# A new order of turns, weighings, copies and exponentials in the second attention

**Profiler page.** One profiled execution on the slowest core, in us unless ns is written; L12 is line 12 of the kernel. 1 busy time (PEld: TensorE's weight loads), 2 busy tenths in 40 slices (PEclk: granted clock), 3 DMA queues, 4 the chain that ended last, 5 costly groups with the idle time before them and its releaser, 6 DMA issues. The chain is left out here.

```text
span 3335.2 us, 42714 instructions
## 1 busy us (share of the span) xinstructions
PE 2935.3 (88%) x17246; PEld 1884.4 (56%) x17246; DVE 1278.9 (38%) x2472; ACT 818.3 (25%) x1394; POOL 304.7 (9%) x441
## 2 busy tenths in 40 slices
PE   5999989888989999997999999888988996877783
PEld 3888657657853333336877878445656883332231
DVE  4321078765731111116365212454554453111113
ACT  5211045543200000004355111333333310000000
POOL 0210000001000000002000000220001101111113
PEclk8999989988999999998999999999998998998897
DMA  7222199052379999996311312200004439999997
GB/s 278 56 79 75 53 395 355 1 178 97 117 318 379 402 403 388 402 380 226 96 38 38 108 60 89 73 8 7 1 1 146 167 107 409 420 421 421 418 414 303
DMA packets 204885, 694.49 MB, mean 208 GB/s; under 512 B 32003, under 2 KB 80054, under 8 KB 154790
## 3 DMA queue, kind: packets, MB, share of 16 engines
q1 hardware_dynamic: 164662, 587.48, 45.4%
q0 software_dynamic: 27520, 75.53, 6.0%
q10 hardware_dynamic: 12528, 29.01, 2.2%
HBM read 579.03 MB, written 138.07 MB: 215 GB/s over the span
## 5 line engine op out<-in xcount | busy, mean ns | idle before, releaser
L2900 PE MATMUL exp_ps_g<-exp_gu,exp_xT 128*64 128x512 f32 x992 | 256.1, 675 | 87.9 <-DMA exp_gu<-in_exp_w 82.7
L2539 PE MATMUL exp_ps_g<-exp_raw,exp_xT 128*32 128x512 f32 x2256 | 313.8, 593 | 8.6 <-ACT exp_xT L2613 8.6
L2900 PEld LDWEIGHTS exp_ps_g<-exp_gu,exp_xT 128*64 128x64 f32 x992 | 84.4, 154 | 239.8 <-issue 203.2
L2539 PEld LDWEIGHTS exp_ps_g<-exp_raw,exp_xT 128*32 128x32 f32 x2256 | 99.6, 110 | 156.0 <-issue 144.0
L731 PE MATMUL inproj_ps<-inproj_w_low,h1T_high 128*128 128x512 f32 (+1 forms) x448 | 176.7, 394 | 1.1 <-DVE inproj_w_low L435 1.1
L732 PE MATMUL inproj_ps<-inproj_w_high,h1T_low 128*128 128x512 f32 (+1 forms) x448 | 176.1, 393 | 0.0
L733 PE MATMUL inproj_ps<-inproj_w_high,h1T_high 128*128 128x512 f32 (+1 forms) x448 | 174.5, 389 | 0.0
L2539 PE MATMUL exp_ps_g<-exp_lent,exp_xT 128*32 128x512 f32 x816 | 168.3, 593 | 3.6 <-ACT exp_xT L2613 3.6
L2562 PE MATMUL exp_ps_y<-exp_raw,exp_hT 128*32 128x512 f32 x1152 | 159.1, 592 | 1.3 <-DVE exp_hT L2665 1.3
L2658 DVE TENSOR_TENSOR exp_h<-exp_sg,exp_ps_g 128x512 f32<-128x512 f32 x24 | 26.2, 1093 | 339.5 <-ACT exp_sg L2619 339.5
L3065 DVE TENSOR_TENSOR exp_h<-exp_sg,exp_ps_g 128x256 f32<-128x256 f32 x32 | 19.6, 611 | 337.8 <-ACT exp_sg L2994 337.8
(11 more groups left out here) (573 smaller groups left out, 6098.4 us busy)
## 6 DMA issues: line engine op xcount, KB each, us to landing
exp_gu<-in_exp_w SPq DMA_DIRECT2D x62, 2048.0 KB, 28.1
exp_dn<-in_exp_w SPq DMA_DIRECT2D x32, 2048.0 KB, 27.1
exp_raw<-in_expert_w_down SPq DMA_DIRECT2D x48, 1024.0 KB, 15.3
exp_raw<-in_expert_w_gate SPq DMA_DIRECT2D x47, 1024.0 KB, 14.7
exp_raw<-in_expert_w_up SPq DMA_DIRECT2D x47, 1024.0 KB, 14.5
scratch_y<-da_zero SPq DMA_DIRECT2D x1, 32768.0 KB, 149.2
scratch_y<-da_zero SPq DMA_DIRECT2D x1, 24576.0 KB, 67.7
exp_lent<-in_expert_w_gate SPq DMA_DIRECT2D x17, 1024.0 KB, 17.2
```

The lines of the kernel that those rows point to most:

```text
L2539: last = nc.tensor.matmul(ps_g[lane, z], xT[:, n % 2, k, lane], weights.ring(of_lane[l])[:, j * F:(j + 1) * F], start=(k == 0), stop=(k == ...
L2900: last = nc.tensor.matmul(ps_g[side(e)], xT[:, m.par, k, side(e)], gu[:, m.buf, :, e, k, :], start=(k == 0), stop=(k == KD - 1))
```

**Starting point.**

| | before |
|---|---|
| time, median of 3 runs | 3332.55 us |
| profiled execution's span | 3335.2 us |
| TensorE busy, over the whole span | 2935.3 us (88%) |
| VectorE busy | 1278.9 us (38%) |
| ScalarE busy | 818.3 us (25%) |
| mean granted TensorE clock | 0.949 |

**Task.**

```python
scale = QK_DIM ** -0.5
for s0 in range(0, S, Q_BLOCK):
    e = s0 + Q_BLOCK
    s = jnp.einsum("bqhd,bkhd->bhqk", q[:, s0:e], k[:, :e]).astype(jnp.float32) * scale
    mask = jnp.arange(e)[None, :] <= (s0 + jnp.arange(Q_BLOCK))[:, None]
    p = jax.nn.softmax(jnp.where(mask, s, -jnp.inf), axis=-1).astype(v.dtype)
    outs.append(jnp.einsum("bhqk,bkhd->bqhd", p, v[:, :e]))
```

**Change tried.** On TensorE the turn comes two units behind the scores instead of four, and the weighing stays four behind. One pass of the loop is now: plain scores n, plain scores n + 1, rotated scores, weighing n - 4, turn n - 2, weighing n - 3, turn n - 1. ScalarE takes the exponential of n first; with five or more key blocks the copy of unit n - 2 stands between the two exponentials, with four or fewer behind both. VectorE takes both maxima first, then copies and divisions in turn. Instructions and shapes are the same.

```diff
--- before.py
+++ after.py
@@ -4027,7 +4027,7 @@
 def mla_attention(core, name, qnT, knT, qrT, krT, v, rq, o_pair, next_slab):
 
     nc = core.nc
-    LAG, HELD = 4, 4
+    TURN_LAG, WEIGH_LAG, HELD = 2, 4, 4
     H = MLA_H
     units = [(qt, h) for qt in reversed(range(TT)) for h in range(H)]
 
@@ -4107,19 +4107,16 @@
                                                     start=(c == 0), stop=(c == qt))
                     last.then_inc(o_done, 1)
 
-                for n in range(0, len(units) + LAG, 2):
-                    if n >= LAG:
-                        turn(n - LAG)
+                for n in range(0, len(units) + WEIGH_LAG, 2):
                     if n < len(units):
                         plain_scores(n)
-                    if n >= LAG:
-                        weigh(n - LAG)
-                        turn(n - LAG + 1)
-                    if n < len(units):
                         plain_scores(n + 1)
                         turned_scores(n)
-                    if n >= LAG:
-                        weigh(n - LAG + 1)
+                    for m in range(2):
+                        if n >= WEIGH_LAG:
+                            weigh(n - WEIGH_LAG + m)
+                        if TURN_LAG <= n < len(units) + TURN_LAG:
+                            turn(n - TURN_LAG + m)
 
             def copy_turned(eng, copy, which, n):
                 for g in range(first_group[n], first_group[n + 1]):
@@ -4150,15 +4147,21 @@
                         act.wait_ge(o_done, n + 1)
                         nc.scalar.copy(high[:, h - 3:h + 1, qt * P:(qt + 1) * P], ps_o[:, h - 3:h + 1]).then_inc(o_high, 1)
 
-                for n in range(0, len(units) + LAG + 2, 2):
-                    if LAG <= n < len(units) + LAG:
-                        for m in range(2):
-                            copy_turned(act, nc.scalar.copy, 0, n - LAG + m)
-                    if n > LAG:
-                        keep_high(n - LAG - 1)
+                for n in range(0, len(units) + WEIGH_LAG, 2):
+                    turning = TURN_LAG <= n < len(units) + TURN_LAG
+                    banks_shared = turning and units[n - TURN_LAG][0] >= 4
                     if n < len(units):
-                        for m in range(2):
-                            exponential(n + m)
+                        exponential(n)
+                    if banks_shared:
+                        copy_turned(act, nc.scalar.copy, 0, n - TURN_LAG)
+                    if n < len(units):
+                        exponential(n + 1)
+                    if turning and not banks_shared:
+                        copy_turned(act, nc.scalar.copy, 0, n - TURN_LAG)
+                    if turning:
+                        copy_turned(act, nc.scalar.copy, 0, n - TURN_LAG + 1)
+                    if n >= WEIGH_LAG:
+                        keep_high(n - WEIGH_LAG + 1)
                     if n == len(units):
                         next_slab.split_high(act)
 
@@ -4192,19 +4195,19 @@
                     ch.link(V.reduce_max(st[:, b, 0:1], ps[:, n % 2, 0:(qt + 1) * P], AX_X))
                     V.scalar_tensor_tensor(st[:, b, 1:2], st[:, b, 0:1], -1.0, rq[:, qt, h:h + 1], ALU.mult, ALU.mult).then_inc(nb_ready, 1)
 
-                for n in range(0, len(units) + LAG + 2, 2):
-                    for m in range(2):
-                        if LAG <= n < len(units) + LAG:
-                            copy_turned(dve, V.tensor_copy, 1, n - LAG + m)
-                        if 2 <= n < len(units) + 2:
-                            divide(n - 2 + m)
+                for n in range(0, len(units) + WEIGH_LAG, 2):
                     if n < len(units):
                         for m in range(2):
                             maximum(n + m)
+                    for m in range(2):
+                        if TURN_LAG <= n < len(units) + TURN_LAG:
+                            copy_turned(dve, V.tensor_copy, 1, n - TURN_LAG + m)
+                        if n < len(units):
+                            divide(n + m)
+                    if n >= WEIGH_LAG:
+                        keep_low(n - WEIGH_LAG + 1)
                     if n == len(units):
                         next_slab.split_low(dve)
-                    if n > LAG:
-                        keep_low(n - LAG - 1)
                 dve.wait_ge(o_read, 2 * TT)
 
 
```

**Effect.** Change in run time: -1.2%.

The kernel after the change takes 3298.28 us, median of four runs (3292.90 to 3306.89), against 3335.22 us for the kernel before in four runs (3331.74 to 3340.77; its first three had the median 3332.55). The ratio is 0.9882, with a 95% interval of 0.9867 to 0.9896: 36.9 us less between the medians, about 39 us by the ratio, twice what was forecast. The profiled span went from 3335.2 to 3293.6 us at a mean granted clock of 0.951.

The account below looks back on a forecast made before the run. The prediction took TensorE to bound the second attention, busy 225.84 of 264 us; gains of about 16 us (middle), 2 (last stages) and 1 (filling and draining) gave 3332.5 - 19 = 3313.5 us, between 3306 and 3325.

Parts of the forecast that it names:

- about 19 us of idle time: TensorE in the second attention: about 16 us from the middle, 2 from the last 40 us, 1 from filling and draining.
- Both mechanisms: TensorE's idle time before matmuls: 20.0 us ended with an exponential, 15.1 us with ScalarE's copy; both waits to go.
- The middle stages: The 200 us between the first 24 and last 40 us of the attention: about 16 of 20.2 us idle go.
- a cover of 4.3 us: Three key blocks: two weighings of 1.16, two turns of 0.60, a plain score of about 0.8 us outlast the exponential.
- The last stages: Last 40 us of the attention, one or two key blocks left: of 12.4 us idle, 2 us go.
- filling and draining: Pipeline fill, the first 24 us with 5.6 us idle, and drain of the attention: together 1 us gained.
- The way to end slower: ScalarE's copy between the exponentials waits for a turn, nothing is gained: near 3356 us; slower had chance 0.06.
- That all of it reaches the end: Behind the attention: DMA moves almost nothing in it, so later stages start earlier by the whole 19 us.

**Why the prediction was right in its cause and wrong in its size.**

The forecast was 3313.5 us, between 3306 and 3325, by removing about 19 us of idle time; measured were 3298.28 us, 37 to 39 us less than before.

**Main cause.** The attention is bound by TensorE, which stopped again and again for other engines. The new order takes 47 of 63 stops away, and the attention, from its first plain scores to the last part of its output, shrank from 262.4 to 222.7 us, 39.7 less. Two mechanisms share this. Weighings no longer wait for the copy of their own turn: with that alone, by a third buffer in the kernel before, the attention shrank by 24.2 us. And two weighings and two turns, instead of one of each, lie over maximum and exponential before the next plain scores: with the change in all else but this double cover, the attention was 12.8 us longer than after it. The remaining 2.7 us is the difference between those two kernels with single cover (238.2 and 235.5 us); their idle time and stops are the same within 0.5 us and one stop, and what differs is the clock, at half for 9.6 us of busy time in one and 3.7 in the other. Both mechanisms were forecast.

**The step that failed: only recorded idle time was taken as what can be won.** The forecast counted the time in which no matmul was recorded and took the busy time as fixed. Idle time in the windows fell from 38.2 to 13.6 us, 24.6 us; busy time fell as well, from 225.8 to 210.4 us, with the same matmuls. Even of idle time it took too little, 19 us where the stops of TensorE hold 24.8 less. And two terms were missing:

- A stop costs more than its row says. Two plain matmuls recorded with 0.91 us let the next matmul start 0.75 us after their own start if nothing holds it; at a stop the last 0.16 us is bare. With the third buffer alone a step with a wait of 0.54 us shortened by 0.70. The stops fell from 63 to 16, which is 7.5 us at 0.16. The Trainium skill, "TensorE: Matmul & The Clock Gate", section "Step-by-step: what each phase is for", says that the drain of one matmul overlaps the fill of the next, and its section "Single matmul latency" gives, for a single bf16 matmul, a constant part of about 166 ns at full clock; the 0.16 us measured here on f32 matmuls agrees.
- The clock. In the kernel before, TensorE ran at half clock (1.2 GHz) for the last 14.1 us of the attention, behind some 10 us in which it was busy for two thirds of the time with no single wait over 0.9 us; after the change only for the last 1.6 us. Both kernels have two more such stretches of 3.4 us each while the pipeline fills. The rows of before, first the 10 us and then the three stretches at half clock:

```profile
2500.00:2509.70 9.70, 6.38 (x45) 4.99 (x44) 5.79 (x24) 4.28 (x15) 0.00 (x0) 0.99 0.00 0
2270.51:2273.93 3.42, 3.42 (x5) 1.35 (x4) 1.56 (x3) 1.10 (x2) 0.00 (x0) 0.50 0.02 5
2280.75:2284.17 3.42, 3.42 (x6) 1.36 (x6) 1.44 (x4) 1.77 (x3) 0.00 (x0) 0.50 0.00 0
2509.45:2523.56 14.11, 10.17 (x37) 6.71 (x35) 8.10 (x30) 4.82 (x15) 0.00 (x0) 0.50 0.00 0
```

  and of after:

```profile
2273.88:2277.29 3.41, 3.41 (x6) 1.35 (x5) 1.39 (x3) 0.94 (x2) 0.00 (x0) 0.50 0.00 0
2284.12:2287.53 3.41, 3.27 (x10) 2.44 (x11) 2.54 (x6) 1.78 (x3) 0.00 (x0) 0.50 0.02 5
2485.50:2487.07 1.57, 0.62 (x2) 0.33 (x2) 1.14 (x1) 0.98 (x2) 0.00 (x0) 0.50 0.00 0
```

  Busy time at half clock fell from 17.0 to 7.3 us. If it would halve at full clock, the difference is worth about 4.9 us. This is an estimate from rows; no run changed the clock alone.

The same account for the five kernels of this study, from one profile each (us; "third buffer": the kernel before without the wait for the copies; "single cover" and "copy behind": the kernel after with one weighing and one turn as cover, and with ScalarE's copy behind both exponentials):

| kernel | attention | idle in stops | stops | busy at half clock |
|---|---|---|---|---|
| before | 262.4 | 37.2 | 63 | 17.0 |
| third buffer | 238.2 | 23.8 | 32 | 9.6 |
| single cover | 235.5 | 23.3 | 33 | 3.7 |
| copy behind | 240.4 | 26.9 | 31 | 10.0 |
| after | 222.7 | 12.4 | 16 | 7.3 |

From before to after, idle time gives 24.8 us, the ends of the stops 7.5 and the clock 4.9: 37.2 of the 39.7 us, so that 2.5 us stay unassigned. In the last three stages, with two and one key blocks and the drain, the same count gives 11.6 us where 9.9 were measured: there the clock term is rather too high, and more than 2.5 us is unassigned before them.

**The middle stages** were to keep about 4 of their 20.2 us of idle time. They kept almost none: for 160 us TensorE was idle for 0.08 us, and the one stop of 0.30 us behind them is at the last pair with three key blocks. The forecast set a cover of 4.3 us, added up from recorded lengths, against 3.0 us until the second exponential with its sum is done (by the rows 2.9). Records overlap, and the rows it took were of weighings and turns of four blocks: in the kernel after, the second plain scores came about 3.1 us behind the rotated scores in the second pair with three key blocks, and 2.96 in the last, where they had to wait. So the cover sufficed with four or more key blocks and in the first pairs with three, but with far less to spare than forecast.

**The last stages**, with one or two key blocks, were to give 2 us, and filling and draining 1 us, since there the chain of maxima and exponential rules. It does rule: with one key block TensorE still waits 0.2 to 0.9 us for each exponential. But the stage with two key blocks shortened by 4.2 us, that with one by 2.8 and the drain by 2.9; their idle time alone fell by 6.0 us (10.9 to 4.9). Filling gave nothing: in the first 24 us idle time rose from 5.6 to 6.3 us. The forecast set the new chain against the old without the wait for the copy, which stood in the old chain as well, between two plain scores; with the third buffer alone these three gained 3.0, 2.8 and 2.1 us. In the last two of them part of that is the clock.

**The way to end slower** was that ScalarE's copy between the two exponentials holds the second one back. It was priced at 1 us for each of the 16 pairs with five or more key blocks and 0.5 us for the others. In the kernel after ScalarE's copies waited for turns 8 times, 3.2 us in all, and with five or more key blocks the second exponential ended about 0.8 us or more before the plain scores that need its buffer. The opposite order is the slow one: with the copy moved behind both, the attention grew by 17.7 us, because with five or more key blocks both turns of a pair use the same two banks and TensorE waited for that copy in all 16 pairs. A delayed exponential has slack there, a delayed copy has none.

**That all of it reaches the end** held: the part behind the attention did not grow (811.6 us before, 806.5 after).

**What to carry to other kernels.**

Where TensorE sets the time, count its stops and not only its idle microseconds: each stop took 0.16 us more here than its row showed, and a stretch of 10 us in which a third of the time was idle was followed by half clock. Let a step use what was made one whole pass of the loop earlier (24.2 us here), and gather the work that waits for nothing behind the step whose answer takes longest (12.8 us). Add up that cover from starts and not from recorded lengths, which overlap. Where one engine's list holds a copy that frees a buffer for the bounding engine and work that still has slack, the copy goes first; that one line was worth 17.7 us of the attention here.

**What the hardware showed that was not expected.**

Busy time is not a fixed sum: the same matmuls took 225.8 us in one order and 210.4 us in the other, in the windows of the attention. And the same code ahead of the attention, which no kernel here changed, took between 2261.2 and 2268.5 us in five profiles, a spread as large as some effects sought; the cause was not looked for. TensorE's clock, too, differs between orders where nothing was sought: while the pipeline fills, it stood at half for 3.4 us with single cover, for 6.8 us in three kernels and for 10.2 us with the copy behind both exponentials.
